# Top-2-of-8 expert stage of a two-layer backbone: rounding remainders written over the raw weights, and dealt out in whole units

## The chip, the cores and the metric

One core of one Trainium2 chip runs the whole kernel in one launch. The metric is device time in microseconds (us). TensorE is called PE here, VectorE DVE, ScalarE ACT, GpSimd POOL in the rows of the profile; SP is the engine that issues the weight loads.

## What is computed

The reference is a two-layer backbone over 512 tokens of width 1024 in fp32: three token mixers per layer, a dense SwiGLU in layer 0, and in layer 1 a SwiGLU of 8 experts of which each of 256 tokens takes 2. The change touches only the expert part:

```python
def moe_swiglu(h, w_router, w1, w3, w2):
    u = h.reshape(n_tok, D)
    logits = jnp.dot(u, w_router).astype(jnp.float32)
    top_logit, top_e = lax.top_k(logits, TOP_K)
    top_w = jax.nn.softmax(top_logit, axis=-1)
    ...
    def expert_block(args):
        xe, e = args
        return (jax.nn.silu(xe @ w1[e]) * (xe @ w3[e])) @ w2[e]
    yb = lax.map(expert_block, (xb, blk_e)).reshape(n_slots, D)
    y = jnp.zeros((n_tok, D), jnp.float32).at[slot_tok].add(yb * slot_w[:, None])
```

w1 and w3 of an expert are 1024 x 2816, w2 is 2816 x 1024.

## The kernel before

Every fp32 product is made of three matmuls on rounded operands (`three`, lines 297 to 299): hi x hi, hi x lo and lo x hi, where hi is the value rounded to the matmul's format and lo is the remainder, value minus hi. So each weight passes through four steps: SP loads it raw from memory (L1935), ScalarE writes the rounded copy hi (L2105), VectorE and GpSimd subtract and write the remainder lo (L2110), and PE multiplies.

The expert stage (`moe_experts`, from L2064) works in units of 128 x 2048 fp32, 1 MB each. An expert has U = 33 units in the order of `plan` (L1916 to L1921): for each of five blocks of 512 columns, two units of w1 and two of w3 (unit numbers u = 0 to 19), then a 256-wide block (u = 20 and 21), then eleven units of w2 (u = 22 to 32). One pass over 8 experts is 264 units. A unit is twelve 512-column matmuls on PE (24 of 256 columns for u = 20 and 21).

There are six raw slots, three hi slots and three lo slots (L1902 to L1905). The order of the work is written out by hand, each engine in program order, with semaphores between them:

- SP loads the unit six ahead of one as soon as both halves of that one's remainder are written (L2176 to L2179).
- ScalarE, at step u, waits until PE has used unit u - 1 (`used`, L2211) and rounds unit u + 2 (AHEAD is 2). Silu and the evacuations of PSUM are placed between the roundings.
- VectorE subtracts the first 1408 of a unit's 2048 elements per partition, GpSimd the other 640 (CUT, L2083); each waits for the rounding (L2108).
- PE waits for both parts of the remainder (L2299, L2300) and runs the unit. After u = 5, 9, 13, 17, 21 and 23 it transposes a block's gated product (`turn_after`, L2337 to L2345), for which VectorE has to have made the product (L2267).

Around the boundary of two experts there is more. After the last unit ScalarE copies the result, weighted, out of PSUM into `ytmp` (L2232, L2233), VectorE casts it to the hi part of `ye` and subtracts the lo part (L2281, L2282). After unit 1 of the next expert PE combines two quarters of it (L2158), after unit 2 the other two, each needing the addition of the quarter before it but one into `yacc` by VectorE (`add_combined`, L2165, placed at VectorE's steps u = 2 and 3). After unit 3 PE waits for all four additions (L2331), transposes the pick (L2333) and multiplies it with the weights (L2335). After units 26 and 28 it gathers the next expert's tokens with the pick of that expert (L2144), which VectorE built at u = 23 (`build_pick`, L2129, L2132). The loops over experts run two experts per round.

Of the kernel before, what the change touches and what calls it, by code (L numbers as in the profile page):

```python
# [41 lines left out]
NE = 8  # L42
# [82 lines left out]
def program(nc, t):  # L125

    ctx = ExitStack()
    with ctx:
# [1777 lines left out]
        M0 = R0 + (RAW_RING + 2 * RING) * 8192  # L1906
# [16 lines left out]
        assert U % RING == 0 and 2 * U % RAW_RING == 0  # L1923
        raw_m = [sem(f"moe_raw_loaded{i}") for i in range(RAW_RING)]
# [5 lines left out]
        def load_moe(sp, expert, x, v):  # L1930

            w, k, a, c, b = plan[v % U]
            slot = (U * x + v) % RAW_RING
            src = w[:, bass.ds(expert, 1), k:k + a, c:c + b].rearrange("p e k n -> p (e k) n")
            sp.dma_start(unit_part(moe_raw, slot, v), src).then_inc(raw_m[slot], 16)  # L1935

        def moe_route(l):
# [17 lines left out]
            with nc.Block() as block:  # L1955
                @block.sync
                def _(sp):
                    sp.dma_start(wr[:, :, :], t["moe_router"][0].rearrange("(k p) n -> p k n", p=P)).then_inc(router_in, 16)
                    for v in range(RAW_RING):
                        load_moe(sp, 0, 0, v)  # L1960
# [103 lines left out]
        def moe_experts():  # L2064
# [18 lines left out]
            CUT = 1408  # L2083
# [4 lines left out]
            names = ("hi_m", "lo_dve", "lo_pool", "used", "pick_ready", "gathered", "xe_act", "xe_dve", "put_sum",  # L2088
                     "put_out", "ws_out", "silu_out", "g_done", "turned", "hi_out", "lo_done", "ye_out", "ye_ready",
                     "combined", "added", "dve_loop", "slot_free")  # L2090
            (hi_m, lo_dve, lo_pool, used, pick_ready, gathered, xe_act, xe_dve, put_sum,
             put_out, ws_out, silu_out, g_done, turned, hi_out, lo_done, ye_out, ye_ready,
             combined, added, dve_loop, slot_free) = (stage_sem(s) for s in names)
# [3 lines left out]
            def part(buf, v):  # L2097
                return unit_part(buf, v % RING, v)

            def raw_slot(x, v):  # L2100
                return (U * x + v) % RAW_RING

            def hi(act, i, x, v):
                act.wait_ge(raw_m[raw_slot(x, v)], 16 * (2 * U // RAW_RING) * i + 16 * ((U * x + v) // RAW_RING + 1))
                act.activation(moe_hi[:, v % RING, :], moe_raw[:, raw_slot(x, v), :], ACT.Copy).then_inc(hi_m, 1)  # L2105

            def lo(eng, i, x, v, a, b, done):
                eng.wait_ge(hi_m, 2 * U * i + U * x + v + 1)  # L2108
                s = v % RING
                eng.tensor_tensor(moe_lo[:, s, a:b], moe_raw[:, raw_slot(x, v), a:b], moe_hi[:, s, a:b].bitcast(F32), ALU.subtract).then_inc(done, 1)  # L2110

            class LoopSteps:


                def __init__(self, sem, per, n):
                    self.sem, self.per, self.n, self.k = sem, per, n, 0

                def __call__(self, eng, ins):
                    self.k += 1
                    ins.then_inc(self.sem, 1)  # L2120
                    eng.wait_ge(self.sem, self.per * self.n + self.k)

                def end(self):
                    assert self.k == self.per, self.k

            def build_pick(dve, step, nn):

                for j in range(2):
                    dve.tensor_scalar(pick[:, j, :], const("iota"), slot_of[:, j, bass.ds(nn, 1)], chosen[:, j, bass.ds(nn, 1)],  # L2129
                                      ALU.is_equal, ALU.mult).then_inc(pick_ready, 1)  # L2130
                dve.wait_ge(pick_ready, 3 * nn + 2)
                dve.tensor_copy(pick_r[:, :, :], pick[:, :, :]).then_inc(pick_ready, 1)  # L2132
# [302 lines left out]
```

## Time and profile before

| | |
|---|---|
| median of 3 runs | 3199.66 us (3195.79 to 3200.26) |
| span of the profiled execution, first to last instruction | 3198.7 us |
| expert stage in it, first gather to last unit | 2311.6 to 3171.6 us |
| PE, DVE, ACT, POOL busy over the whole span | 89%, 45%, 40%, 47% |

No time of the profiled execution is recorded but its span. The page lists matmuls with modelled ends: one of 512 columns counts 0.39 us while the next starts 0.23 us later, so start times say more than busy times. An engine's instruction that is held by something other than a semaphore counts as busy while it is held. "<-" names who ended an engine's idle time.

### The profile page before, as it was taken

Reading aid. Unit: us, or ns where it says so; the run is one execution under the profiler, and the core shown is the slowest. Engines: PE = TensorE matmul, PEld = TensorE weight load, DVE = VectorE, ACT = ScalarE, POOL = GpSimd, SP = SyncE. Lnnn points to the kernel's source line nnn. Section 1 sums busy time; section 2 is a strip of 40 time slices with the busy share of each in tenths; the row PEclk is TensorE's granted clock in tenths of the full one; section 3 lists DMA queues with packets and bytes.
Section 4 is the critical chain, followed back from the end, with each engine's and each line's share of the span. In section 5 each row is a group of like instructions: output and inputs, shape, how many; then the busy total and the mean of one; then the engine's idle time right before and its main releaser. Section 6 shows DMA issues by size and latency. Waiting matters only on the chain. (4 is left out here: it accounts for less than half of the span.)

```text
span 3198.7 us, 35049 instructions
## 1 busy us (share of the span) xinstructions
PE 2844.9 (89%) x12871; PEld 2201.6 (69%) x12871; DVE 1451.9 (45%) x1831; ACT 1286.0 (40%) x1532; POOL 1515.1 (47%) x600
## 2 busy tenths in 40 slices
PE   5998999899889699997789898988699999999997
PEld 2774677777757578876564676756577787778775
DVE  2384223321341323301363333242467877787876
ACT  2420232241242343322430433334266676667765
POOL 0330234143303334433320652725288898889986
PEclk8998999999999899999899999989699999999999
DMA  5234323123203123322234431513289999999996
GB/s 189 79 117 133 110 88 92 40 82 90 66 14 92 53 79 92 104 79 67 66 106 132 131 110 49 157 53 118 80 305 314 328 342 325 321 318 339 338 312 243
DMA packets 271658, 492.34 MB, mean 154 GB/s; under 512 B 14576, under 2 KB 102928, under 8 KB 271376
## 3 DMA queue, kind: packets, MB, share of 16 engines
q1 hardware_dynamic: 271288, 490.18, 46.9%
q8 instruction: 101, 1.65, 0.2%
q14 instruction: 53, 0.43, 0.0%
q10 hardware_dynamic: 216, 0.07, 0.0%
HBM read 489.16 MB, written 1.05 MB: 153 GB/s over the span
## 5 line engine op out<-in xcount | busy, mean ns | idle before, releaser
L278 POOL TENSOR_TENSOR unit_lo<-raw_units,unit_hi 128x1024 fp32r<-128x1024 f32 x248 | 593.2, 2414 | 1188.5 <-ACT unit_hi L270 1188.5
L2110 POOL TENSOR_TENSOR moe_unit_lo<-moe_raw,moe_unit_hi 128x640 fp32r<-128x640 f32 x266 | 742.4, 2818 | 160.1 <-ACT moe_unit_hi L2105 159.9
L2110 DVE TENSOR_TENSOR moe_unit_lo<-moe_raw,moe_unit_hi 128x1408 fp32r<-128x1408 f32 x266 | 542.2, 2046 | 179.6 <-ACT moe_unit_hi L2105 178.1
L2105 ACT ACTIVATE moe_unit_hi<-moe_raw 128x2048 fp32r<-128x2048 f32 x266 | 510.0, 1919 | 275.9 <-PE bank L299 269.2
L270 ACT ACTIVATE unit_hi<-raw_units 128x1024 fp32r<-128x1024 f32 (+1 forms) x250 | 247.5, 1039 | 740.8 <-PE bank L299 581.7
L297 PE MATMUL bank<-unit_hi,hT_hi 128*128 128x512 f32 x880 | 351.8, 400 | 40.8 <-POOL unit_lo L278 13.6
L298 PE MATMUL bank<-unit_lo,hT_hi 128*128 128x512 f32 x880 | 348.3, 396 | 0.0
L299 PE MATMUL bank<-unit_hi,hT_lo 128*128 128x512 f32 x880 | 347.7, 395 | 0.0
L297 PE MATMUL bank<-moe_unit_hi,xe_T_hi 128*128 128x512 f32 (+1 forms) x768 | 298.1, 388 | 11.9 <-DVE moe_unit_lo L2110 8.3
L299 PE MATMUL bank<-moe_unit_hi,xe_T_lo 128*128 128x512 f32 (+1 forms) x768 | 289.8, 377 | 0.0
L298 PE MATMUL bank<-moe_unit_lo,xe_T_hi 128*128 128x512 f32 (+1 forms) x768 | 289.1, 376 | 0.0
L297 PE MATMUL bank<-hT_hi,unit_hi 128*128 128x512 f32 (+1 forms) x560 | 221.6, 396 | 19.6 <-PEq L481 11.5
L297 PEld LDWEIGHTS bank<-unit_hi,hT_hi 128*128 128x128 f32 x880 | 168.8, 192 | 86.0 <-issue 38.2
L298 PE MATMUL bank<-hT_lo,unit_hi 128*128 128x512 f32 (+1 forms) x560 | 220.7, 394 | 0.0
L299 PE MATMUL bank<-hT_hi,unit_lo 128*128 128x512 f32 (+1 forms) x560 | 220.6, 394 | 0.0
L299 PEld LDWEIGHTS bank<-unit_hi,hT_lo 128*128 128x128 f32 x880 | 168.8, 192 | 36.1
L298 PEld LDWEIGHTS bank<-unit_lo,hT_hi 128*128 128x128 f32 x880 | 169.1, 192 | 34.5
L297 PEld LDWEIGHTS bank<-moe_unit_hi,xe_T_hi 128*128 128x128 f32 x768 | 146.8, 191 | 53.3 <-issue 21.3
L1799 POOL TENSOR_TENSOR unit_lo<-raw_units,unit_hi 128x1024 fp32r<-128x1024 f32 x44 | 109.7, 2515 | 144.6 <-ACT unit_hi L1812 144.6
L299 PEld LDWEIGHTS bank<-moe_unit_hi,xe_T_lo 128*128 128x128 f32 x768 | 146.7, 191 | 27.2
L297 PE MATMUL bank<-unit_hi,outT_hi 128*128 128x512 f32 x384 | 152.8, 398 | 12.6 <-PEq L982 3.5
L298 PEld LDWEIGHTS bank<-moe_unit_lo,xe_T_hi 128*128 128x128 f32 x768 | 147.2, 192 | 22.6
(369 smaller groups left out, 4569.2 us busy)
## 6 DMA issues: line engine op xcount, KB each, us to landing
moe_raw<-in_moe_w SPq DMA_DIRECT2D x270, 1024.0 KB, 5.3
raw_units<-in_w_in SPq DMA_DIRECT2D x160, 512.0 KB, 3.8
ada_unit<-in_ada_w SPq DMA_DIRECT2D x40, 1024.0 KB, 5.2
raw_units<-in_ffn_w SPq DMA_DIRECT2D x66, 512.0 KB, 3.7
raw_units<-in_w_branch SPq DMA_DIRECT2D x48, 512.0 KB, 3.7
ada_first<-in_ada_w SPq DMA_DIRECT2D x8, 1024.0 KB, 12.0
raw_units<-in_w_out SPq DMA_DIRECT2D x16, 512.0 KB, 3.7
constants<-in_consts SPq DMA_DIRECT2D x1, 1123.0 KB, 6.5
```

Source lines behind the costliest of these rows:

```text
L270: act.activation(half_of(view(whi, g), half), half_of(view(raw, g), half), ACT.Copy).then_inc(hi_ready, 1)
L278: eng.tensor_tensor(lo, whole, hi.bitcast(F32), ALU.subtract).then_inc(lo_ready, 1)
L297: pe.matmul(out, a[0], w[0], start=first, stop=False)
L298: pe.matmul(out, a[0], w[1], start=False, stop=False)
L299: return pe.matmul(out, a[1], w[0], start=False, stop=last)
L1799: pool.tensor_tensor(flat(wlo, g, half), flat(raw, g, half), flat(whi, g, half).bitcast(F32), ALU.subtract).then_inc(lo_ready, 1)
L2105: act.activation(moe_hi[:, v % RING, :], moe_raw[:, raw_slot(x, v), :], ACT.Copy).then_inc(hi_m, 1)
L2110: eng.tensor_tensor(moe_lo[:, s, a:b], moe_raw[:, raw_slot(x, v), a:b], moe_hi[:, s, a:b].bitcast(F32), ALU.subtract).then_inc(done, 1)
```

## The change

The three lo slots go. There are eight raw slots, and the remainder is written over the raw values in place (`moe_lo` lies at the address of `moe_raw`), so a slot is free for its next load only when PE has used the unit: SP now waits on `used`. There are four hi slots, and ScalarE rounds three units ahead instead of two. A remainder isn't cut any more: units whose number is 2 modulo 3 are subtracted whole by GpSimd, the others whole by VectorE (33 is a multiple of 3, so the pattern is alike in every expert).

Besides, GpSimd builds the pick, behind its step u = 12, from a copied column of the routing table; ScalarE writes the hi part of `ye` straight from PSUM in two halves, and VectorE the lo part of each half from PSUM; `ytmp` isn't used any more; and each loop runs all eight experts in one round, so that the loads have fixed addresses. Six units are loaded ahead in the routing stage as before, two more at the head of the expert stage.

```diff
-        RAW_RING, RING, AHEAD = 6, 3, 2
-        moe_raw = at("moe_raw", [P, RAW_RING, 2048], F32, R0)
-        moe_hi = at("moe_unit_hi", [P, RING, 2048], F32R, R0 + RAW_RING * 8192)
-        moe_lo = at("moe_unit_lo", [P, RING, 2048], F32R, R0 + (RAW_RING + RING) * 8192)
...
+        SLOTS, RING, AHEAD, EARLY = 8, 4, 3, 6
+        moe_raw = at("moe_raw", [P, SLOTS, 2048], F32, R0)
+        moe_lo = at("moe_unit_lo", [P, SLOTS, 2048], F32R, R0)
+        moe_hi = at("moe_unit_hi", [P, RING, 2048], F32R, R0 + SLOTS * 8192)
...
-            CUT = 1408
...
+                act.activation(moe_hi[:, at_unit % RING, :], moe_raw[:, at_unit % SLOTS, :], ACT.Copy).then_inc(hi_m, 1)
+
+            def pool_takes(at_unit):
+                return at_unit % 3 == 2
+
+            def lo(eng, i, x, v, done):
+                at_unit = U * x + v
+                if pool_takes(at_unit) != (done is lo_pool):
+                    return
+                eng.wait_ge(hi_m, NE * U * i + at_unit + 1)
+                eng.tensor_tensor(moe_lo[:, at_unit % SLOTS, :], moe_raw[:, at_unit % SLOTS, :],
+                                  moe_hi[:, at_unit % RING, :].bitcast(F32), ALU.subtract).then_inc(done, 1)
+
+            def build_pick(pool, nn):
+
+                pool.tensor_copy(column[:, :, :], route[:, 0:2, :, bass.ds(nn, 1)].rearrange("p a j e -> p a (j e)")).then_inc(column_out, 1)
+                pool.wait_ge(column_out, nn + 1)
+                pool.sem_inc(pick_turn, 1)
                 for j in range(2):
...
+                    pool.tensor_scalar(pick[:, j, :], const("iota"), column[:, 0, j:j + 1], column[:, 1, j:j + 1],
+                                       ALU.is_equal, ALU.mult).then_inc(pick_ready, 1)
+                pool.wait_ge(pick_ready, 3 * nn + 2)
+                pool.sem_inc(pick_turn, 1)
+                pool.tensor_copy(pick_r[:, :, :], pick[:, :, :]).then_inc(pick_ready, 1)
...
+                    with sp.Fori(0, passes) as i:
+                        for x in range(NE):
+                            for v in range(SLOTS, U + SLOTS):
+                                sp.wait_ge(used, sp.snap(NE * U * i + (U * x + v - SLOTS + 2)))
                                 sp.sem_inc(slot_free, 1)
...
+                            for u in range(U):
+                                lo(pool, i, x, u + AHEAD, lo_pool)
+                                if u == 12:
+                                    pool.wait_ge(put_sum, n + 1)
+                                    pool.sem_inc(pick_turn, 1)
+                                    build_pick(pool, n + 1)
...
-                            act.activation(ytmp[:, 0:512], ps[6][:, :], ACT.Copy, scale=w_slot[:, 0:1])
-                            act.activation(ytmp[:, 512:D], ps[7][:, :], ACT.Copy, scale=w_slot[:, 0:1]).then_inc(ye_out, 1)
+                            act.wait_ge(combined, 4 * n + 4)
+                            for half in range(2):
+                                act.activation(ye[0][:, half * 512:(half + 1) * 512], ps[6 + half][:, :], ACT.Copy,
+                                               scale=w_slot[:, 0:1]).then_inc(ye_out, 1)
...
-                                if u == up + 1:
-                                    build_pick(dve, None, n + 1)
...
-                            dve.wait_ge(ye_out, n + 2)
-                            step(dve, dve.tensor_copy(ye[0][:, :], ytmp[:, :]))
-                            dve.tensor_tensor(ye[1][:, :], ytmp[:, :], ye[0][:, :].bitcast(F32), ALU.subtract).then_inc(ye_ready, 1)
-                            step.end()
+                            dve.wait_ge(ws_out, n + 1)
+                            for half in range(2):
+                                cs = slice(half * 512, (half + 1) * 512)
+                                dve.wait_ge(ye_out, 2 * n + half + 3)
+                                dve.scalar_tensor_tensor(ye[1][:, cs], ps[6 + half][:, :], w_slot[:, 0:1], ye[0][:, cs].bitcast(F32),
+                                                         ALU.mult, ALU.subtract).then_inc(ye_ready, 1)
...
+                                at_unit = U * x + u
+                                if pool_takes(at_unit):
+                                    pe.wait_ge(lo_pool, U // 3 * n + u // 3 + 1)
+                                else:
+                                    pe.wait_ge(lo_dve, (U - U // 3) * n + u - u // 3 + 1)
```

## Rows read from the trace of the kernel before

**Rows 1.** Windows: stretch, length, busy (count) of PE, PEld, DVE, ACT, POOL; clock; DMA share; GB/s
```profile
2530.00:2640.00 110.00, 106.05 (x512) 86.74 (x512) 86.74 (x59) 77.22 (x55) 98.71 (x35) 1.00 0.93 328
```

**Rows 2.** Waits in 2310 to 3170 us: who waited for whom, total us, times, longest
```profile
ACT moe_unit_hi L2105 <- PE bank L299: 269.2, 245, 8.6
...
PE bank L297 <- DVE moe_unit_lo L2110: 11.2, 13, 1.7
```

**Rows 3.** Timeline: start us, us, engine, operation; single remainders of VectorE and GpSimd
```profile
2522.86 1.63 DVE L2110 TENSOR_TENSOR moe_unit_lo<-moe_raw,moe_unit_hi 128x1408 fp32r<-128x1408 f32 x1 [0.86 <-ACT moe_unit_hi L2105]
2522.91 3.00 POOL L2110 TENSOR_TENSOR moe_unit_lo<-moe_raw,moe_unit_hi 128x640 fp32r<-128x640 f32 x1 [2.99 <-ACT moe_unit_hi L2105]
...
2514.40 2.60 POOL L2110 TENSOR_TENSOR moe_unit_lo<-moe_raw,moe_unit_hi 128x640 fp32r<-128x640 f32 x1 [0.30 <-ACT moe_unit_hi L2105]
2515.84 2.65 DVE L2110 TENSOR_TENSOR moe_unit_lo<-moe_raw,moe_unit_hi 128x1408 fp32r<-128x1408 f32 x1
```

**Rows 4.** Timeline of the middle of an expert: GpSimd, PE's unit starts, one rounding
```profile
2558.54 57.12 POOL L2110 TENSOR_TENSOR moe_unit_lo<-moe_raw,moe_unit_hi 128x640 fp32r<-128x640 f32 x20 [0.31 <-ACT moe_unit_hi L2105]
...
2556.35 0.39 PE L297 MATMUL bank<-moe_unit_hi,xe_T_hi 128*128 128x512 f32 x1
...
2559.07 0.60 PE L2344 MATMUL bank<-constants,moe_prod 128*128 128x128 f32 x4
...
2614.40 0.40 PE L297 MATMUL bank<-moe_unit_hi,moe_gT_hi 128*128 128x512 f32 x1
...
2556.55 1.92 ACT L2105 ACTIVATE moe_unit_hi<-moe_raw 128x2048 fp32r<-128x2048 f32 x1 [1.15 <-PE bank L299]
```

**Rows 5.** Single lines: duration ns min/median/max, first and last start, forms; subtractions
```profile
L2110 DVE TENSOR_TENSOR moe_unit_lo<-moe_raw,moe_unit_hi x266: 1610/2002/3003, 2317.0 to 3171.0; 128x1408 fp32r<-128x1408 f32 x133
...
L1830 DVE TENSOR_TENSOR ffn_gT_lo<-ffn_prod,ffn_gT_hi x22: 691/693/2693, 1155.7 to 1375.3; 128x512 f32 x22
...
L2110 POOL TENSOR_TENSOR moe_unit_lo<-moe_raw,moe_unit_hi x266: 1546/2957/3032, 2312.4 to 3171.5; 128x640 fp32r<-128x640 f32 x133
...
L1799 POOL TENSOR_TENSOR unit_lo<-raw_units,unit_hi x44: 2375/2402/2847, 1131.9 to 1364.4; 128x1024 fp32r<-128x1024 f32 x44
```

**Rows 6.** Single lines, as above: VectorE's cast of ye and its addition from PSUM
```profile
L2281 DVE CAST moe_ye_hi<-moe_ytmp x8: 1858/1898/1906, 2430.9 to 3173.1; 128x1024 fp32r<-128x1024 f32 x8
...
L2165 DVE TENSOR_TENSOR moe_y<-moe_y,bank x36: 672/675/689, 2335.9 to 3180.1; 128x512 f32<-128x512 f32 x36
```

**Rows 7.** Timeline of two boundaries: read of the result, pick, gather, and again
```profile
2641.32 0.69 ACT L2232 ACTIVATE moe_ytmp<-bank,w_slot 128x512 f32<-128x512 f32 x1 [0.86 <-PE bank L299]
...
2659.85 0.39 PE L2335 MATMUL bank<-moe_route,pick 128*128 x3
...
2727.82 1.44 PE L2144 MATMUL bank<-pick_r,moe_h_hi 128*128 128x128 f32 x11 [0.32 <-DVE moe_gT_lo L2272]
...
2748.16 0.69 ACT L2232 ACTIVATE moe_ytmp<-bank,w_slot 128x512 f32<-128x512 f32 x1 [0.82 <-PE bank L299]
...
2764.93 0.50 PE L2335 MATMUL bank<-moe_route,pick 128*128 x4
```

**Rows 8.** Timeline of the stage's end: read of the result, first combine
```profile
3171.77 0.69 ACT L2232 ACTIVATE moe_ytmp<-bank,w_slot 128x512 f32<-128x512 f32 x1 [0.82 <-PE bank L299]
...
3176.25 0.79 PE L2158 MATMUL bank<-moe_ye_hi,put 128*128 128x512 f32 x1 [4.51 <-DVE moe_ye_lo L2282]
```

**Rows 9.** Loads of the expert weights, whole run
```profile
DMA to landing us min/median/max: 4.8/5.3/14.2
```

**Rows 10.** Windows, columns as in the first group: two boundaries
```profile
2650.00:2654.00 4.00, 3.90 (x10) 3.09 (x11) 4.00 (x3) 0.00 (x0) 1.45 (x1) 0.58 0.65 195
...
2753.00:2760.00 7.00, 5.84 (x25) 4.24 (x23) 6.83 (x3) 6.38 (x5) 7.00 (x3) 1.00 0.99 343
```

**Rows 11.** Timeline: PE's first matmul after an idle time at two boundaries
```profile
2650.10 0.50 PE L297 MATMUL bank<-moe_unit_hi,xe_T_hi 128*128 128x512 f32 x1 [1.71 <-DVE moe_unit_lo L2110]
...
2760.79 0.50 PE L2158 MATMUL bank<-moe_ye_hi,put 128*128 128x512 f32 x1 [1.95 <-DVE moe_y L2165]
```

More of the change, by code:

```diff
@@ L1922, in program @@
         U = len(plan)
-        assert U % RING == 0 and 2 * U % RAW_RING == 0
-        raw_m = [sem(f"moe_raw_loaded{i}") for i in range(RAW_RING)]
+        assert NE * U % RING == 0 and NE * U % SLOTS == 0
+        raw_m = [sem(f"moe_raw_loaded{i}") for i in range(SLOTS)]
         def unit_part(buf, slot, v):
@@ L1928, in unit_part, with load_moe @@
             return buf[:, slot, 0:a * b].rearrange("p (a b) -> p a b", b=b)
[L1930 removed]
+        def load_moe(sp, x, v):
             w, k, a, c, b = plan[v % U]
[L1933 to L1934 removed]
+            slot = (U * x + v) % SLOTS
+            src = w[:, (x + v // U) % NE, k:k + a, c:c + b]
             sp.dma_start(unit_part(moe_raw, slot, v), src).then_inc(raw_m[slot], 16)
@@ L1958, in _ @@
                     sp.dma_start(wr[:, :, :], t["moe_router"][0].rearrange("(k p) n -> p k n", p=P)).then_inc(router_in, 16)
-                    for v in range(RAW_RING):
-                        load_moe(sp, 0, 0, v)
+                    for v in range(EARLY):
+                        load_moe(sp, 0, v)
                     sp.wait_ge(router_in, 16)
@@ L2107, in lo @@
[L2107 to L2124, printed above, removed]
@@ L2126, in build_pick @@
-            def build_pick(dve, step, nn):
-                for j in range(2):
[L2129 to L2132, printed above, removed]
+             combined, added, slot_free, pick_turn) = (stage_sem(s) for s in names)
@@ L2186, in _ @@
                     passes = pool.value_load(n_pass[0:1, 0:1], min_val=1, max_val=2)
+                    build_pick(pool, 0)
                     for v in range(AHEAD):
-                        lo(pool, 0, 0, v, CUT, 2048, lo_pool)
-                    with pool.Fori(0, passes * (NE // 2)) as i:
-                        for x in range(2):
-                            for v in range(AHEAD, U + AHEAD):
-                                lo(pool, i, x, v, CUT, 2048, lo_pool)
+                        lo(pool, 0, 0, v, lo_pool)
+                    with pool.Fori(0, passes) as i:
+                        for x in range(NE):
+                            n = NE * i + x
+                            for u in range(U):
[4 more added lines that the diff above has]
+                                    build_pick(pool, n + 1)
                 @block.scalar
@@ L2206, in _ @@
                         xe_out(copy, 0, p, 0, xe_act, act)
-                    with act.Fori(0, passes * (NE // 2)) as i:
-                        for x in range(2):
-                            n = 2 * i + x
+                    with act.Fori(0, passes) as i:
+                        for x in range(NE):
+                            n = NE * i + x
                             for u in range(U):
@@ L2292, in _ @@
                         gather(pe, 0, p)
-                    with pe.Fori(0, passes * (NE // 2)) as i:
-                        for x in range(2):
-                            n = 2 * i + x
+                    with pe.Fori(0, passes) as i:
+                        for x in range(NE):
+                            n = NE * i + x
                             pe.wait_ge(xe_act, 2 * n + 2)
```

59 lines of the change are left out of this document (23 added, 36 removed).

## Prediction

> **What bounds the kernel now.** I read the table of windows first, then the waits, then the timeline of single engines. Within an expert every engine is nearly full and none is idle for long: in 110 us PE counts 106.05 us, GpSimd 98.71 us, the DMA share is 0.93 and the granted clock 1.00 [rows 1]. So busy shares name no bound; two things do. The waits say that ScalarE is held by PE (269.2 us: the rounded slot has to be free), while PE waits for a remainder only 11.2 us in 13 pieces [rows 2]. And the timeline of the two subtracting engines shows why GpSimd looks full. Where VectorE starts 0.05 us earlier it takes its undisturbed 1.63 us, and GpSimd ends 1.42 us after it; where GpSimd is running first, VectorE (2515.84) ends 1.49 us after GpSimd's end at 2517.00 [rows 3]. They do not share: one subtraction waits out the other's, so a unit costs 1.49 + 1.42 = 2.91 us of a common resource (I call it the turn). GpSimd runs 20 units in 57.12 us, 2.86 us each, without a gap, and PE's own start times give 58.05 us for the 20 units from 2556.35 to 2614.40, 2.90 us each [rows 4]. PE alone would need 2.72 us for a unit (twelve matmuls, 2556.35 to 2559.07 in the same stretch) plus 0.36 us for the transposes of a block of four, some 2.82 us. In the middle of an expert the turn is the bound, by a hair, and PE is the next.
>
> **The change, part by part.** *The remainder.* A whole unit on VectorE: its shortest is 1610 ns for 1408 elements and 691 ns for 512, 1.026 ns an element, so 2.27 us for 2048, and 2.14 us when it had been waiting (0.13 us of start-up is then hidden). GpSimd: 1546 ns for 640, 2402 ns for 1024, 2.23 ns an element, 4.69 us for 2048, 4.56 us after a wait [rows 5]. Three units now cost 4.56 + 2.14 + 2.20 = 8.90 us of the turn, 2.97 us a unit, against 2.91 us. The split barely moves (GpSimd 31% to 33% of the elements), so the bound of the middle stays where it is. But one wait can now be 4.6 us. That a subtraction is waited out whole is shown for 1024 elements: the 512-wide VectorE subtraction of the dense stage takes 691 ns alone and up to 2693 ns beside a GpSimd one of 2402 ns [rows 5]. The Trainium skill ("SBUF — State Buffer", section "Who interferes with whom") calls the shared port pair an exclusive lock, held for the whole instruction by whichever engine starts first; no row here is as long as 2048 elements. By that rule the schedule below holds as it stands; if the lock were given back after the 2.4 us that rows show, the wait ahead of the pick would shrink by up to 1.6 us and the second rival would gain.
>
> *VectorE's small work.* Ahead of the combine, the cast (L2281) takes about 1.9 us because it queues for the turn; operations that read PSUM do not stretch (L2165: 672 to 689 ns) [rows 6]. The new remainder of ye reads PSUM, in halves of about 0.68 us, right behind ScalarE's halves. The pick goes to GpSimd at u = 12: four small operations. No row shows them there; below by nothing, if they fall into a gap of the turn, above by 3 us, if each also stands behind a subtraction. I take 1.5 us, about 0.35 us apiece (the 640-wide one scaled down, with a start-up). The tables that ScalarE loads at each loop head, the loop heads and the fixed DMA addresses I cost at nothing by themselves: they lie in the boundary measured next.
>
> *The boundary between experts.* Before, from ScalarE's first read of the result to the matmul with the pick there are 18.53 us or 16.77 us (four of the first kind, three of the second; mean 17.78), from the pick to the gather 67.97 us (one of eight, alike to 0.2 us; I use 67.9), from the gather to the next result 20.34 us [rows 7]. Now the same walk after the change, with t = 0 where PE ends the last unit; the result of PE is seen 0.20 us later and a rounding takes 1.92 us [rows 4], so a rounded unit is there 2.12 us after PE ends the unit four before it. PE: units 0 and 1 to 5.44, two combines (four matmuls, 0.95 us) to 6.39, unit 2 to 9.11, two combines to 10.06, unit 3 to 12.78. Unit 2 is GpSimd's (-0.60 to 4.09). VectorE waits it out and takes unit 3 to 6.23 and unit 4 to 8.50. Unit 5 is GpSimd's: rounded at 7.56, it waits for unit 4 and runs to 13.06. Unit 6, rounded at 11.23, stands behind it to 15.20 on VectorE, and the last two additions into yacc stand behind unit 6 in VectorE's order: 16.55. PE needs them before the pick: it idles from 12.78 to 16.6, and the interval between ScalarE's read and the pick's matmul becomes 16.65 us. Gain 1.13 us x 7 = 7.9 us. The first additions cost PE nothing now, since unit 5 isn't VectorE's; the stall that was ahead of combine 2 moves to the pick.
>
> *Pick to gather.* Because PE is late, unit 4 ends at 19.9, unit 8 is rounded at 22.0, and GpSimd's turn has stood empty for it. From there the turn is full: units 8 to 28 are seven triples, 62.4 us, and the pick 1.5 us, to 85.9; the gather waits for gT behind unit 28 (0.41 us) and starts at 86.4. From the pick's matmul at 16.85 that is 69.55 us against 67.9: a loss of 1.65 us x 8 = 13.2 us. Bounds: 66.3 us, if PE were never held (23 units at 2.72 us, two of them 0.17 us longer, five and a half transposes, the pick), and 71.1 us with the dear pick. The last part, 20.1 us for 20.34, gains 0.2 us x 8 = 1.6 us.
>
> *The end and the start.* After the last unit there were 4.48 us from ScalarE's read to the combine [rows 8]; 1.28 us of ScalarE's halves, 0.68 us of VectorE and the hand-overs leave 2.1 us: gain 2.4 us, which keeps its cover only while the last loads, now issued when PE ends a unit, land in time. They land in 5.3 us in the median, 14.2 us at most [rows 9]. A slot is freed only when PE is done with the unit, but with eight slots its load still has four units, 11.6 us. SP queues nothing else. The other new waits are long met: ScalarE's for the combines before it writes ye (with the next roundings behind it) and GpSimd's for the pick's use at u = 3 (with unit 17 behind it) come many units after their releasers. At the start one more rounding and the pick on GpSimd replace work on VectorE; I take nothing, within 2 us.
>
> *The clock.* In the stretch 2650 to 2654 the granted clock is 0.58 instead of 1.00 (of the two levels, mostly 1.2 GHz), which costs 0.42 x 4 = 1.7 us [rows 10]. It follows PE's idle 1.71 us at 2650.10; an idle 1.95 us at 2760.79 [rows 11] is followed by none, the clock in 2753 to 2760 being 1.00 [rows 10]. The first kind of boundary has it, four times, and its price is inside the 18.53 us. The new idle time of 3.8 us is longer than both, so I expect the low level after it at seven boundaries, at 0 to 1.7 us each, since part of it falls where the turn is the bound: 0.85 x 7 = 6.0 us.
>
> Sum: -7.9 + 13.2 - 1.6 - 2.4 + 6.0 = +7.3 us. The profiled execution's span is 3198.7 us, the only time that stands with it; the median of the three runs, 3199.66 us, is 0.96 us above. 3198.7 + 7.3 + 0.96 = 3207.0 us.
>
> **The rivals.** *The same sum without the low clock:* +1.3 us, 3201 us. For it: an idle 1.95 us had no price; against it: the new one is twice as long. *The deeper ring absorbs the waits (not slower):* the pick operations fall into gaps, VectorE gets its turn within GpSimd's long instruction, the middle runs at PE's 66.3 us (-1.6 x 8 = -12.8), unit 6 isn't held (pick 1.6 us earlier: -2.7 x 7 = -18.9), with the gains of 1.6 and 2.4: -35.7 us, 3164 us; half of it is 3182 us. For it: a unit has three PE units now from rounding to use, not two. Against it: the turn's own sum. It decides where the turn's share of an expert falls under 66 us. *The low clock at the pick in full and a second time* ahead of the transposes of block 2, where unit 15 stands behind unit 14 and PE idles some 2 us: 7 x 0.85 + 8 x 1.7 = 19.6 us more, 3227 us. *Loads become the bound:* a landing of 14.2 us against 11.6 us leaves 2.6 us, once an expert 21 us; 3221 us without the low clock.
>
> **How the numbers follow.** Forecast 0.36, without the low clock 0.28, absorbed 0.22, low clock twice 0.10, loads 0.04. About 0.2% is what a measurement tells from no change here, 6.4 us: 3193.3 to 3206.1. The forecast's own range, 3202 to 3213, reaches a little into it (0.08). Faster 0.22; within 0.28 + 0.08 = 0.36; slower 0.28 + 0.14 = 0.42. Cases of both signs hold most of the chance, so the range runs from below half of the absorbed case to the doubled clock: 3177 to 3226 us.
>
> **What would show it.** Right: VectorE's whole unit shows 2.27 us or up to 4.7 us more and GpSimd's 4.7 us and up to 6.8; PE's longest idle time stands ahead of the pick's transposes, ended by VectorE's addition, at every boundary; the pick-to-gather time is over 69 us; the clock falls behind the pick. Wrong: a VectorE subtraction that ends inside GpSimd's; PE idle under 2 us ahead of the pick; pick to gather under 67 us; or roundings that wait for loads.

## The result and the profile after

The changed kernel takes 3228.43 us in the median (3226.6 to 3229.7) beside 3197.88 us for the kernel before in the same comparison, a ratio of 1.0094 with an interval of 1.008 to 1.0108: some 30 us slower. The profiled execution spans 3226.2 us where the one before spans 3198.7 us. These 27.5 us are explained here, laid over the stretches that the prediction used, each summed over all experts from the timelines:

| stretch | before, us | after, us | difference | forecast |
|---|---|---|---|---|
| read of the result to pick, 7 boundaries | 124.4 (18.53 or 16.77 each) | 114.4 (16.33 each) | -10.0 | -7.9 |
| pick to gather, 8 experts | 543.4 (67.9 each) | 580.1 (72.30 each, one 73.87) | +36.7 | +13.2 and clock +6.0 |
| gather to read of the result, 8 | 20.33 each | 20.37 each | +0.3 | -1.6 |
| last read to first combine | 4.48 | 2.28 | -2.2 | -2.4 |
| start of the stage, and after the last combine | | | +1.4, +1.2 | 0 |

The rows sum to 27.4 us; the rest is rounding, and the last 1.2 us were not followed. Most of the loss is in one stretch, from the pick to the gather. The 1.4 us at the start hide a second, smaller one. From the end of the last matmul ahead of the stage to the first pick it takes 38.0 us instead of 33.2; the stages ahead of it happened to end 3.4 us earlier in this execution (over all runs they end at 2302.7 to 2308.3 us). PE's two longest waits there, of the kernel before and then of the kernel after:

```profile
PE bank L2144 <- DVE xe_T_hi L2150: 3.8, 1, 3.8
PE bank L2144 <- DVE pick_r L2132: 3.5, 1, 3.5
...
PE bank L2135 <- DVE xe_T_hi L2141: 5.7, 1, 5.7
PE bank L2135 <- POOL pick_r L2123: 5.0, 1, 5.0
```

The first gather waits for the pick, which GpSimd now builds; the rest of the 4.8 us is the idle time ahead of the first pick (2.7 us, where it was 0.2).

One boundary and the expert behind it, timeline of the kernel after (start, duration, engine, line, operation; in brackets the idle time ahead of it and who ended it):

```profile
2544.44 0.69 ACT L2230 ACTIVATE moe_ye_hi<-bank,w_slot 128x512 fp32r<-128x512 f32 x1 [0.88 <-PE bank L299]
...
2551.80 5.29 POOL L2110 TENSOR_TENSOR moe_unit_lo<-moe_raw,moe_unit_hi 128x2048 fp32r<-128x2048 f32 x1 [3.53 <-ACT moe_unit_hi L2100]
...
2555.51 3.73 DVE L2110 TENSOR_TENSOR moe_unit_lo<-moe_raw,moe_unit_hi 128x2048 fp32r<-128x2048 f32 x1 [1.70 <-ACT moe_unit_hi L2100]
...
2559.17 1.27 DVE L2156 TENSOR_TENSOR moe_y<-moe_y,bank 128x512 f32<-128x512 f32 x2
...
2560.49 0.44 PE L2332 MATMUL bank<-constants,pick 128*128 128x128 f32 x2 [3.16 <-DVE moe_y L2156]
...
2560.77 0.39 PE L2334 MATMUL bank<-moe_route,pick 128*128 x3
...
2590.01 2.25 POOL L2115 COPY pick_column<-moe_route 128x4 f32 x1
...
2592.47 3.26 POOL L2119 TENSOR_SCALAR pick<-constants,pick_column 128x128 f32<-128x128 f32 x2 [0.21 <-POOL pick_column L2115]
...
2595.90 0.40 POOL L2123 CAST pick_r<-pick 128x256 fp32r<-128x256 f32 x1 [0.17 <-POOL pick L2119]
...
2592.86 0.66 PE L2343 MATMUL bank<-constants,moe_prod 128*128 128x128 f32 x4 [1.71 <-DVE moe_prod L2263]
...
2606.49 0.66 PE L2343 MATMUL bank<-constants,moe_prod 128*128 128x128 f32 x4 [2.03 <-DVE moe_prod L2263]
...
2633.05 1.66 PE L2135 MATMUL bank<-pick_r,moe_h_hi 128*128 128x128 f32 x13 [0.37 <-DVE moe_gT_lo L2268]
```

The first five rows are the predicted queue. GpSimd's unit 5 runs to 2557.09; VectorE's unit 6 became ready at 2555.51, waits it out and ends at 2559.24, 2.15 us later, so 1.58 of its 3.73 us are waiting. Only then come the two additions, in VectorE's order, and PE, idle for 3.16 us, goes on with the pick. Before, VectorE ended 1.49 us after GpSimd in the same way [rows 3]; now the remainder that is waited out is a whole unit. The later idle times of 1.71 and 2.03 us stand ahead of the transposes of blocks 2 and 3, and VectorE's product ends both. The waits of the kernel after in 2310 to 3200 us (total, times, longest), and below them those of the kernel before for the same additions, at the combine (L2158) and at the pick (L2333):

```profile
PE bank L2343 <- DVE moe_prod L2263: 30.1, 16, 2.1
...
PE bank L2332 <- DVE moe_y L2156: 24.8, 8, 3.2
...
PE bank L2158 <- DVE moe_y L2165: 8.0, 8, 2.0
...
PE bank L2333 <- DVE moe_y L2165: 1.7, 5, 0.4
```

PE waits 55 us in 24 pieces for small operations of VectorE, against 9.7 us in 13 before, when no product was waited for. For a remainder itself, 11.2 us in 13 pieces before [rows 2], it now doesn't wait at all. And behind the longest of them the clock falls; windows, with the columns of [rows 1]:

```profile
2530.00:2640.00 110.00, 102.73 (x495) 84.92 (x494) 82.19 (x46) 72.24 (x51) 60.16 (x15) 0.98 0.90 317
2558.00:2561.00 3.00, 0.51 (x5) 0.51 (x6) 3.00 (x4) 1.28 (x1) 0.00 (x0) 1.00 0.84 247
2561.00:2565.00 4.00, 4.00 (x13) 3.20 (x13) 2.30 (x3) 0.39 (x1) 0.00 (x0) 0.59 0.22 85
```

PE does almost nothing in 2558 to 2561, and in the 4 us behind it the granted clock is 0.59, mostly the lower of its two levels (1.2 of 2.4 GHz): 0.41 x 4 = 1.6 us. It happens behind each of the eight picks, and in one expert a second time: that is the one with 73.87 us, 1.57 us over its seven siblings. Nine stretches at 1.6 us make 14.4 us. None of them lies at a boundary, where the kernel before had four. The first row, against [rows 1], shows PE losing 3.3 us of 110 while GpSimd is busy for 60 us instead of 99: GpSimd has become idler, and PE too.

The lengths of the remainders, of the kernel after (min/median/max in ns):

```profile
L2110 DVE TENSOR_TENSOR moe_unit_lo<-moe_raw,moe_unit_hi x178: 2273/2308/6599, 2311.4 to 3196.6; 128x2048 fp32r<-128x2048 f32 x178
...
L2110 POOL TENSOR_TENSOR moe_unit_lo<-moe_raw,moe_unit_hi x89: 4552/4637/6551, 2312.6 to 3199.4; 128x2048 fp32r<-128x2048 f32 x89
```

The estimates from shorter pieces [rows 5] were 2.27 and 4.69 us. The Trainium skill ("GPSIMD Engine Reference", its table of measured elementwise times in §3.1) gives 4497 and 2293 ns for an addition of two tensors of 2048 elements on the two engines; the medians here are 3.1% and 0.7% above that. 6599 is the stage's first VectorE remainder, which waited out 4.45 us of one of GpSimd's and then took 2.15.

### The profile page after: what moved, and what is told of

Same layout as the page of the kernel before. It is cut to its first block and busy times, and to the rows that moved or that the text cites. A ratio compares the mean times of both kernels' runs of the same rounds, so it can differ in the third digit from the quotient of the medians.

```text
span 3226.2 us, 33953 instructions
## 1 busy us (share of the span) xinstructions
PE 2838.4 (88%) x12871; PEld 2209.7 (68%) x12871; DVE 1436.1 (45%) x1716; ACT 1281.9 (40%) x1527; POOL 1261.6 (39%) x459
## 3 DMA queue, kind: packets, MB, share of 16 engines
q8 instruction: 96, 1.57, 0.2%
## 5 line engine op out<-in xcount | busy, mean ns | idle before, releaser
L2110 DVE TENSOR_TENSOR moe_unit_lo<-moe_raw,moe_unit_hi 128x2048 fp32r<-128x2048 f32 x178 | 566.7, 3204 | 211.2 <-ACT moe_unit_hi L2100 210.4
L2110 POOL TENSOR_TENSOR moe_unit_lo<-moe_raw,moe_unit_hi 128x2048 fp32r<-128x2048 f32 x89 | 440.3, 4947 | 404.4 <-ACT moe_unit_hi L2100 404.4
L270 ACT ACTIVATE unit_hi<-raw_units 128x1024 fp32r<-128x1024 f32 (+1 forms) x250 | 247.6, 1039 | 740.1 <-PE bank L299 580.1
```

The lines of the kernel that those rows point to most:

```text
L270: act.activation(half_of(view(whi, g), half), half_of(view(raw, g), half), ACT.Copy).then_inc(hi_ready, 1)
L2110: eng.tensor_tensor(moe_lo[:, at_unit % SLOTS, :], moe_raw[:, at_unit % SLOTS, :], moe_hi[:, at_unit % RING, :].bitcast(F32), ALU.subtract ...
```

## The experiments

Theory: two engines that subtract take one turn after the other. The sum of the turns is about what it was, but a single wait is now up to 4.6 us, VectorE's small operations stand behind it in program order, PE waits for these, and the clock falls behind PE's idle time. Rivals: the pick on GpSimd is what costs; the low clock alone is; the new ring or the boundary is at fault. Where `pool_takes` is changed, PE's waits are counted to match. Times are medians with the ratio to the kernel before in the same comparison.

**all_vector.** VectorE takes every remainder; the ring, the boundary and the pick on GpSimd stay.

```diff
 def pool_takes(at_unit):
-    return at_unit % 3 == 2
+    return False
```

> The changed kernel with every unit's remainder whole on VectorE; GpSimd only builds the pick. Theory (the turn): the two engines' subtractions exclude each other, an element costs 2.2 ns of it on GpSimd and 1.03 ns on VectorE, and in the changed kernel VectorE's additions and block products stand behind GpSimd's 4.6 us. Without GpSimd a unit costs 2.27 us and the turn is gone as a bound: VectorE's durations are all 2.27 to 2.31 us, the idle time ahead of the pick falls from 3.3 to about 0.5 us, those ahead of block transposes (1.9 and 2.2 us) vanish, pick to gather falls from 72.3 to 66.5 to 67.5 us; the median is 3155 to 3175 us, below both kernels. Rival (the ring: slots freed by PE instead of by the remainder, four rounded slots): nothing of that is touched, 3215 to 3230 us. Rival (GpSimd's help is needed, VectorE becomes the bound with 33 x 2.3 us and its small work): slower than 3230 us.

3161.19 us, 0.9889 (0.9872 to 0.9905): 67 us under the changed kernel. Pick to gather is 65.96 us, read to pick 14.8 us.

```profile
L2110 DVE TENSOR_TENSOR moe_unit_lo<-moe_raw,moe_unit_hi x267: 2280/2291/2364, 2311.2 to 3132.7; 128x2048 fp32r<-128x2048 f32 x134
```

```profile
2530.00:2640.00 110.00, 107.04 (x521) 88.76 (x520) 95.03 (x60) 77.14 (x55) 4.06 (x4) 1.00 0.97 344
```

The first row is a single line's, the second a window with the columns of [rows 1]. No remainder is held any more (2364 ns at most), the clock stays at 1.00, and VectorE has room for all the work (95 of 110 us). The ring, the new boundary and the pick on GpSimd, all still there, are not what costs the 30 us by themselves.

**before_all_vector.** The same in the kernel before: GpSimd's waits and loop go.

```diff
-            CUT = 1408
+            CUT = 2048
```

> The kernel before with the cut at 2048: VectorE takes every remainder, GpSimd none; nothing else is changed. Theory (the turn bounds the middle of an expert at 2.91 us a unit): a unit costs 2.27 us, PE's 2.82 us becomes the bound, 20 units in the middle take 56.5 to 57 us instead of 58.05, the cast of ye takes 0.7 instead of 1.9 us; 3160 to 3185 us. Rival (GpSimd's share relieves VectorE, 264 x 2.27 us and 165 us of small work in 860 us are too much): slower than 3198 us.

3168.71 us, 0.9909 (0.9892 to 0.9925); pick to gather 65.98 us, read to pick 14.92 or 17.46 us. So the turn did bound the middle of the kernel before, as the prediction read it: without it the stretch falls from 67.9 us to PE's own pace, put at 66.3 us there. And the rest of the change, with GpSimd's remainders out of both kernels, is worth 3168.71 - 3161.19 = 7.5 us as a gain.

**split.** The changed kernel with each unit cut again, 1408 to VectorE and 640 to GpSimd; the subtraction works on a:b, and PE waits for both parts.

```diff
 def lo(eng, i, x, v, done):
     at_unit = U * x + v
-    if pool_takes(at_unit) != (done is lo_pool):
-        return
+    a, b = (1408, 2048) if done is lo_pool else (0, 1408)
```

> The changed kernel with each unit cut again, 1408 elements on VectorE and 640 on GpSimd; ring, loads, pick and boundary stay as changed. Theory (whole units: one wait of 4.6 us ahead of VectorE's other work): the turn is 2.91 us a unit as before the change, no wait is over 1.5 us; the idle time ahead of the pick is under 2 us and none stands ahead of the block transposes; 3180 to 3197 us. Rival (the ring or the loads cost the 30 us): 3220 to 3230 us. Rival (the pick on GpSimd costs them): also 3220 to 3230 us.

3202.48 us, 1.0016 (1.0005 to 1.0026): 26 us of the loss are gone, which ends 5.5 us above the expected range. Pick to gather is 69.03 us where the clock holds (67.4 in the last expert), 70.5 us where it doesn't. The rest has its place; the first fence is the timeline of this kernel, the second its waits:

```profile
2583.32 1.59 POOL L2114 COPY pick_column<-moe_route 128x4 f32 x1
...
2585.13 3.05 POOL L2118 TENSOR_SCALAR pick<-constants,pick_column 128x128 f32<-128x128 f32 x2 [0.21 <-POOL pick_column L2114]
...
2588.71 7.35 POOL L2109 TENSOR_TENSOR moe_unit_lo<-moe_raw,moe_unit_hi 128x640 fp32r<-128x640 f32 x3
```

```profile
PE bank L297 <- issue: 18.7, 8, 2.6
```

GpSimd, which here has a piece of every unit, is away for 5.4 us with the pick, and PE idles once an expert, 8 times up to 2.6 us, at the units behind it: its next piece starts at 2588.71 and takes 2.91 us, and PE goes on at 2591.72. So the cut into whole units is most of the loss, and the pick on GpSimd is costly in its own right.

**pick_vector.** The changed kernel with the pick back on VectorE, behind its step u = 23 (`up` + 1), from the routing table as before.

```diff
-                                if u == 12:
-                                    pool.wait_ge(put_sum, n + 1)
-                                    pool.sem_inc(pick_turn, 1)
-                                    build_pick(pool, n + 1)
...
+                                if u == up + 1:
+                                    build_pick(dve, n + 1)
```

> The changed kernel with the pick back on VectorE at u = 23, as before the change; GpSimd only subtracts. Theory (the pick holds GpSimd for 6.3 us, four operations with waits for the turn between them, and unit 17 stands behind it): the idle time ahead of block 3's transposes (2.2 us) and the gather's 0.5 us shrink, pick to gather falls from 72.3 to 70.5 to 71.5 us; 3212 to 3222 us. Rival (the turn is full whoever builds the pick): 3225 to 3232 us.

3219.55 us, 1.0062 (1.0045 to 1.0079): 8.9 us back. Pick to gather is 71.65 us, 70.03 us where the clock holds, against 72.30 and (in filler, below) 70.70. So the pick's place is worth 0.7 us an expert, and the clock falls in five experts instead of all eight; 70.03 still lies 2.1 us over before.

**order.** VectorE's small operations go ahead of the remainder at three steps: the last two additions (u = 3) and the products of blocks 2 and 3 (u = 12 and 16).

```diff
-                                lo(dve, i, x, u + AHEAD, lo_dve)
+                                late = u in (3, 12, 16)
+                                if not late:
+                                    lo(dve, i, x, u + AHEAD, lo_dve)
...
+                                if late:
+                                    lo(dve, i, x, u + AHEAD, lo_dve)
```

> The changed kernel with VectorE's program order turned at its steps u = 3, 12 and 16: the additions and block products come ahead of the remainder of units 6, 15 and 19 instead of behind it. Units, engines and the sum of the turn stay. Theory (VectorE's small work queued behind a subtraction that waits out GpSimd's 4.6 us is what PE waits for): the idle time of 3.3 us ahead of the pick and the 1.9 and 2.2 us ahead of the transposes of blocks 2 and 3 shrink to under 0.5 us, the low clock behind the pick goes with them, read to pick falls from 16.3 to about 13.5 us and pick to gather from 72.3 to 68 to 70 us; 3170 to 3195 us. Rival (the sum of the turn sets the time, PE would only wait elsewhere, at the remainders themselves): 3215 to 3230 us.

3191.94 us, 0.9975 (0.9965 to 0.9985): 36 us back, within the range. But only one half is as expected. Read to pick falls to 12.97 us, the wait ahead of the pick is gone, and these seven boundaries are 23.5 us of the gain. Pick to gather stays at 71.7 us (70.13 with the clock held) where 68 to 70 was expected, because the idle time went to another place, GpSimd's unit 17 behind the pick; waits of this kernel:

```profile
PE bank L297 <- POOL moe_unit_lo L2110: 24.5, 8, 3.4
```

**order_pick.** Both edits together, so that neither place is left.

> The changed kernel with VectorE's order turned as in the run order, and the pick back on VectorE as in pick_vector; GpSimd still takes every third unit whole. Theory (after the order is mended, PE's idle 3.4 us in the middle of an expert is GpSimd's unit 17, late because the pick holds GpSimd for 6.3 us): that idle time goes; what remains over all_vector_order (3145 us) is the turn's sum of 8.9 us for three units, pick to gather 68 to 70 us against 66.0; 3165 to 3182 us. Rival (the turn is so full that the idle time only moves): 3187 to 3195 us.

3198.44 us, 1.0004 (0.9994 to 1.0014): the theory's 3165 to 3182 fell, and the rival (idle time only moves) was nearer. Waits of this kernel:

```profile
PE bank L297 <- DVE moe_unit_lo L2110: 23.2, 8, 3.0
```

One of them in its timeline:

```profile
2590.31 4.61 POOL L2110 TENSOR_TENSOR moe_unit_lo<-moe_raw,moe_unit_hi 128x2048 fp32r<-128x2048 f32 x1 [2.90 <-ACT moe_unit_hi L2100]
...
2590.68 10.79 DVE L2110 TENSOR_TENSOR moe_unit_lo<-moe_raw,moe_unit_hi 128x2048 fp32r<-128x2048 f32 x3
...
2597.13 0.50 PE L297 MATMUL bank<-moe_unit_hi,xe_T_hi 128*128 128x512 f32 x1 [2.90 <-DVE moe_unit_lo L2110]
```

PE again idles for 3 us once an expert, now for a remainder of VectorE's: GpSimd's unit 17 took the turn 0.4 us ahead of VectorE's unit 16 (2590.31 against 2590.68), which PE wants first. Unit 16, the first of the three in the second row, waits to 2594.92 and ends at 2597.07. While GpSimd holds the turn for 4.6 us at a time and the turn is full, taking the small work out of one wait lets another wait end last.

**filler.** Is it the low clock alone? Twelve matmuls whose result nobody reads are put into the idle time ahead of the pick.

```diff
                                 if u == 3:
+                                    for f in range(12):
+                                        pe.matmul(ps[6 + f % 2][:, :], put[:, 0:P], ye[0][:, 0:512], start=True, stop=True)
                                     pe.wait_ge(added, 4 * n + 4)
```

> The changed kernel with twelve extra matmuls of 512 columns (2.7 us, into a bank that isn't in use, nothing reads them) ahead of PE's wait for the last additions; they replace idle time of 3.3 us by work and move nothing else. Theory (the low clock after this idle time is a cost of its own, 1.7 us at each of eight picks, in full on PE's path): the stretches of low clock behind the pick go, pick to gather falls by 1.7 to 70.6 us, 3212 to 3217 us. Rival (the low clock falls where the turn is the bound anyway and costs little): 3226 to 3232 us.

3224.86 us, 1.0077 (1.0061 to 1.0094): 3.6 us back, not the 11 to 16 us expected. Windows of this kernel, columns as before:

```profile
2564.00:2568.00 4.00, 4.00 (x22) 3.37 (x21) 2.60 (x3) 0.91 (x2) 0.00 (x0) 1.00 0.31 119
...
2608.00:2612.00 4.00, 3.80 (x14) 3.11 (x15) 4.00 (x2) 1.16 (x3) 3.98 (x1) 0.68 0.64 260
```

Behind the pick the clock now stays at 1.00; it falls instead behind the next long idle time, 2.1 us ahead of block 3, which in the changed kernel had a price in one expert of eight. It falls seven times from pick to gather, where the changed kernel has nine. Pick to gather is still 72.3 us, and 70.70 us in the one expert without such a stretch: the low clock costs 1.6 us an expert. Filling a single idle time doesn't rid one of it while others follow.

**shift.** GpSimd takes units 0, 3, 6, ... instead of 2, 5, 8, ..., so that its own unit 6 takes the place of the remainder ahead of the last additions.

```diff
-    return at_unit % 3 == 2
+    return at_unit % U % 3 == 0
```

> The changed kernel with GpSimd taking units 0, 3, 6, ... of an expert instead of 2, 5, 8, ...; the turn's sum is the same. Theory (what counts is which small work of VectorE stands behind a blocked unit): unit 6 is GpSimd's, so the last additions stand behind unit 5 alone; the idle time ahead of the pick falls under 1 us and the low clock behind it goes; unit 15 is GpSimd's, so the idle time ahead of block 2's transposes goes, while unit 7 and unit 25 now come right behind a GpSimd unit and block 0 and the last block get 1 to 2 us; 3195 to 3215 us. Rival (the sum of the turn alone sets the time, wherever the waits fall): 3224 to 3232 us.

3256.08 us, 1.0186 (1.0169 to 1.0203): the slowest of all, and a miss of theory and rival alike. Timeline of this kernel:

```profile
2549.84 4.64 POOL L2110 TENSOR_TENSOR moe_unit_lo<-moe_raw,moe_unit_hi 128x2048 fp32r<-128x2048 f32 x1 [4.78 <-ACT moe_unit_hi L2100]
...
2551.59 7.24 DVE L2110 TENSOR_TENSOR moe_unit_lo<-moe_raw,moe_unit_hi 128x2048 fp32r<-128x2048 f32 x2 [0.86 <-ACT moe_unit_hi L2100]
2558.76 1.27 DVE L2156 TENSOR_TENSOR moe_y<-moe_y,bank 128x512 f32<-128x512 f32 x2
...
2559.48 0.60 PE L2149 MATMUL bank<-moe_ye_hi,put 128*128 128x512 f32 x1 [3.79 <-DVE moe_y L2156]
```

The idle time ahead of the pick is gone; 3.79 us stand ahead of combine 2 instead, because VectorE's unit 4 waits out GpSimd's unit 3 (to 2554.48), and the first additions stand behind units 4 and 5. In the rest of the expert PE waits for products three times, up to 3.7 us. The clock falls at every boundary and once more in every expert: 74.0 us from pick to gather.

**five_apart and five_ahead.** Is it how much GpSimd takes, or where? Both give it five units of 33. In the first (the diff shows it) they lie away from VectorE's small work, in the second, with (5, 10, 14, 18, 24) in the same line, just ahead of it.

```diff
-    return at_unit % 3 == 2
+    return at_unit % U in (7, 11, 15, 19, 30)
```

> The changed kernel, but GpSimd takes five units of an expert instead of eleven: 7, 11, 15, 19 and 30, which are those behind which VectorE's block products stand, so that at these steps VectorE has no remainder to make and its products are early; the rest is VectorE's. Five units of 4.6 us and 28 of 2.2 us are 85 us of the turn, far under PE's 98 us. Theory (the length of a single wait ahead of VectorE's small work is what costs, not GpSimd's share): read to pick as in all_vector (14.8 us), pick to gather 66.0 to 67.5 us; 3160 to 3175 us. Rival (the time follows GpSimd's share: five elevenths of the way from 3161 to 3228 us): 3188 to 3195 us.

> The same five units' worth for GpSimd, but 5, 10, 14, 18 and 24: each comes directly ahead of a unit behind which an addition, a block product or the last remainder of gT stands in VectorE's order. The turn's sum is the same 85 us. Theory (the single wait): PE idles some 3 us ahead of the pick and 1 to 2 us ahead of the transposes of blocks 1, 2 and 3, with low clock behind some; 3205 to 3240 us. Rival (the share): 3188 to 3195 us, as the run with units 7, 11, 15, 19 and 30.

five_apart 3175.6 us, 0.9928 (0.9911 to 0.9944), half a microsecond over its range; five_ahead 3224.24 us, 1.0082 (1.0065 to 1.0099). The same share of GpSimd, and 49 us between them; five_ahead, with less than half of the change's share, costs nearly as much as the change. Waits of five_apart, then of five_ahead:

```profile
PE bank L2343 <- DVE moe_prod L2263: 9.5, 8, 1.2
```

```profile
PE bank L2343 <- DVE moe_prod L2263: 35.2, 32, 1.4
...
PE bank L2332 <- DVE moe_y L2156: 22.4, 8, 2.8
```

In five_ahead PE idles 2.8 us ahead of the pick and some 1.4 us at most, four times an expert, ahead of transposes, and the clock falls (72.85 us from pick to gather, 71.25 where it holds). In five_apart one idle time of 1.2 us is left from pick to gather (ahead of the pick there is that of all_vector, up to 1.5 us at combine 2), and the clock stays up (67.5 us). This settles the theory's main step: what costs is a long wait for the turn with work queued behind it that PE wants, not GpSimd's share as such. It is settled where the turn isn't full: the expectation puts it at 85 us an expert for these two. With eleven whole units on GpSimd it is 11 x 8.9 = 98 us, and that sum counts too: in filler, pick_vector, order and order_pick pick to gather is 70.0 to 70.7 us where the clock holds, wherever the idle time stands, against 65.96 us in all_vector.

**all_vector_order.** The version that this points to: no remainder on GpSimd, and the additions ahead of VectorE's remainder at u = 2 and 3.

```diff
-                                lo(dve, i, x, u + AHEAD, lo_dve)
                                 if u in (2, 3):
                                     for c in (2 * u - 4, 2 * u - 3):
                                         add_combined(dve, n, c)
+                                lo(dve, i, x, u + AHEAD, lo_dve)
```

> Every remainder on VectorE as in the run all_vector, and besides the additions into yacc ahead of the remainder at VectorE's steps u = 2 and 3. Theory: what is left at the boundary (1.6 us ahead of combine 2, 0.2 us ahead of the pick) is VectorE's order; read to pick falls from 14.8 to 13.0 to 13.4 us, pick to gather stays at 66.0; 3145 to 3152 us. Rival (the idle time only moves to the remainder of unit 5 or 6, which is now later by 1.4 us): 3158 to 3164 us.

3145.25 us, 0.9832 (0.9816 to 0.9849): 83 us under the changed kernel, 53 us under the one before. Window of this kernel:

```profile
2530.00:2640.00 110.00, 110.00 (x540) 92.48 (x539) 96.86 (x62) 77.68 (x56) 9.86 (x6) 1.00 0.98 347
```

PE counts as busy in all of the 110 us: read to pick is 12.75 us, pick to gather 65.97 us. From expert to expert PE is the bound now.

## Why the prediction came out as it did

*The direction and the mechanism were right.* The walk through the boundary put the pick at 16.6 us from the end of the last unit; it stands at 16.25. It named the wait (additions behind unit 6 behind GpSimd's unit 5), and PE's longest idle time between two experts is there at every boundary, 3.16 us for the 3.8 us put. The step that no row had shown, a wait for a whole unit of 2048 elements, holds in full: 2.15 us from GpSimd's end to VectorE's, and so with all 80 of VectorE's remainders that began inside one of GpSimd's (2.14 to 2.16 us). The Trainium skill's rule of an exclusive lock for the whole instruction ("SBUF — State Buffer", "Who interferes with whom") agrees with it up to 4.6 us. In the middle GpSimd starts a unit at 2614.65 and the next at 2623.60, 8.95 us for three units where 8.90 was put. And the interval at the end shrank by 2.2 us for 2.4.

*The sum, +7.3 us, was 20 us short of +27.5*, and the median of 3228.43 us lies 2.4 us above the range. Four terms carry that.

- The low clock: 6.0 us were put, 0.85 at each of seven boundaries. It costs 1.6 us in full at nine places, 14.4 us: 8.4 us too little. The step that failed is "part of it falls where the turn is the bound". A slower PE frees its rounded slots later, so unit 8's turn, with the turn empty until then, began at 23.5 us instead of 22.0 (2567.75 below); the delay is handed on, not hidden. The walk also left out that the first expert's pick has no boundary ahead of it and still an idle time: eight places, not seven.
- Pick to gather without the clock: 1.65 us an expert were put, (36.7 - 14.4) / 8 = 2.8 us were measured, 9.1 us more in the sum. About 0.35 of this 1.15 is the pick's matmul being earlier than put, a shift from the term ahead. The rest is the turn itself. Its seven triples and the pick were put at 62.4 + 1.5 = 63.9 us; from unit 8's start to unit 28's end they take 64.8 us (2567.75 to 2632.57).
- Gather to the next result: 0.2 us an expert were to be gained, none was (+0.3 us in all). 1.6 us in the estimate and 0.3 in the measurement make 1.9 us.
- The start of the stage was put at nothing, within 2 us. It costs 4.8 us, of which 1.4 show in the sum of this execution.

Where the 0.9 us of the turn lie, timeline of the kernel after:

```profile
2567.75 4.62 POOL L2110 TENSOR_TENSOR moe_unit_lo<-moe_raw,moe_unit_hi 128x2048 fp32r<-128x2048 f32 x1 [10.66 <-ACT moe_unit_hi L2100]
...
2587.71 4.50 DVE L2110 TENSOR_TENSOR moe_unit_lo<-moe_raw,moe_unit_hi 128x2048 fp32r<-128x2048 f32 x1 [1.55 <-ACT moe_unit_hi L2100]
...
2592.73 2.33 DVE L2110 TENSOR_TENSOR moe_unit_lo<-moe_raw,moe_unit_hi 128x2048 fp32r<-128x2048 f32 x1
...
2596.27 4.62 POOL L2110 TENSOR_TENSOR moe_unit_lo<-moe_raw,moe_unit_hi 128x2048 fp32r<-128x2048 f32 x1
2598.28 4.75 DVE L2110 TENSOR_TENSOR moe_unit_lo<-moe_raw,moe_unit_hi 128x2048 fp32r<-128x2048 f32 x1 [3.22 <-ACT moe_unit_hi L2100]
2602.96 0.68 DVE L2268 TENSOR_TENSOR moe_gT_lo<-bank,moe_gT_hi 128x512 fp32r<-128x512 f32 x1
2603.56 2.28 DVE L2110 TENSOR_TENSOR moe_unit_lo<-moe_raw,moe_unit_hi 128x2048 fp32r<-128x2048 f32 x1
...
2614.65 4.63 POOL L2110 TENSOR_TENSOR moe_unit_lo<-moe_raw,moe_unit_hi 128x2048 fp32r<-128x2048 f32 x1 [4.37 <-ACT moe_unit_hi L2100]
2623.60 4.63 POOL L2110 TENSOR_TENSOR moe_unit_lo<-moe_raw,moe_unit_hi 128x2048 fp32r<-128x2048 f32 x1 [4.32 <-ACT moe_unit_hi L2100]
```

The pick's four operations hold GpSimd for 6.3 us (2590.01 to 2596.27), above the 3 us given as their upper bound. But for 4.5 us of that VectorE subtracts units 15 (2590.06 to 2592.21) and 16 (2592.73 to 2595.06), so the turn is without a subtraction for 1.7 us where 1.5 were put: 0.2 us of the 0.9. Most of the rest is a gap that the walk had at nothing. Between units 18 and 19 VectorE makes the remainder of gT, and for 0.53 us (2603.03 to 2603.56) nobody has the turn. With the pick on VectorE 0.7 us an expert come back, while the wait at the gather grows from 0.4 to 1.2 us.

Against these stands the boundary, which gained 10.0 us for 7.9: the 16.33 us are 0.32 under the walk's 16.65, seven times. Together 8.4 + 9.1 + 1.9 - 2.1 + 0.2 at the end + 2.6 at the start and behind the last combine = 20.1 us, with rounding. One bound was not well summed: PE's own 66.3 us doesn't come out of the terms named beside it, which make some 65.2; all_vector shows 65.96.

*The rivals.* The low clock priced in full and twice (3227 us) comes to within 2 us of the median, which is luck and not its mechanism: the second stretch exists in one expert of eight, and the idle time ahead of block 2 has no low clock. What it had right is that the clock costs its full price. The deeper ring did not absorb the waits: no VectorE remainder ended inside one of GpSimd's. Loads were no bound; they land in 5.2 us in the median.

*One thing was read too weakly.* "In the middle of an expert the turn is the bound, by a hair" was right: without it the kernel before is 30 us faster (before_all_vector), 15.5 us of it from pick to gather and 12.3 us at the boundaries. The prediction asked what the cut does to the turn's sum, and found nearly nothing; the longer single wait it followed to one place, the pick, and only as a rival to a second. The runs show that it comes out wherever PE's next need stands behind it: a small operation of VectorE (shift), or a remainder itself (order, order_pick).

## What to carry to other kernels

Where two engines can't run an operation side by side, dealing it out in larger pieces keeps the sum and lengthens the single wait; look in the slower partner's shadow for small operations of the other engine that the bound engine wants, for that is where it comes out. Put such small work ahead of the long instruction in program order, or leave the shared operation to the faster engine if it has room: here VectorE alone was 67 us faster than the shared remainders, 83 us with the additions put first. A cost that no row shows, such as a first operation of its kind on GpSimd, deserves a wide bound upwards; and how long an engine is away isn't yet what that costs, since the other can use the turn meanwhile.

## What the runs showed of the hardware

- In the changed kernel the granted clock falls nine times from pick to gather, behind 3.16 us of PE's idle time ahead of the pick (0.59 over 4 us); with that idle time filled it falls seven times, behind the next one of 2.1 us ahead of block 3 (0.68 over 4 us). Each time costs about 1.6 us of an expert (73.87 against 72.30 us in the changed kernel, 72.3 against 70.70 in filler), even ahead of a stretch in which the turn is full.
- Small operations on GpSimd: one comparison of 128 elements per partition takes 0.81 us at its median, the copy of four elements 0.19 us at its shortest. Beside VectorE's subtractions the copy takes 2.25 us, two comparisons 3.26 us, and the pick's four operations 6.3 us with 0.2 us between dependent ones.
- Which instruction started first doesn't always say who waits. VectorE's unit 16 starts 0.26 us into GpSimd's first comparison (2592.73 against 2592.47) and takes its 2.33 us; it is the second comparison that waits for its end.
- A VectorE remainder can take 6599 ns for 2.3 us of work, with nothing in the waits to show it: the engine counts as busy while it is held. A line's maximum beside its minimum gives it away.
